# Last rows of a hybrid layer: one block added by ScalarE and GpSimd, three scaled by them and stored by GpSimd

## Chip, cores and metric

The kernel runs on one core of a Trainium2 chip. The metric is the device time of one execution in microseconds (us). The median of three runs before the change is 1481.96 us.

## What is computed

One inference step of a layer: a projected hybrid mixer (a state-space branch and a sparse attention branch), then a hierarchical mixture of experts with two of 32 experts for each of 640 tokens, then a final RMSNorm. The end of it, which the change concerns:

```python
def rmsnorm(x, g):
    xf = x.astype(jnp.float32)
    y = xf * lax.rsqrt(jnp.mean(xf * xf, axis=-1, keepdims=True) + EPS)
    return (y * g.astype(jnp.float32)).astype(x.dtype)

# moe_sublayer: top_w are the weights of the two experts of a token
    combine = jnp.sum(jax.nn.one_hot(eid, N_EXPERTS, dtype=f32) * top_w[..., None], axis=1)
    for e in range(N_EXPERTS):
        he = jax.nn.silu(h @ w1[e]) * (h @ w3[e])
        y = y + combine[:, e:e + 1] * (he @ w2[e]).astype(f32)
    return x + y.astype(x.dtype)

    y_prompt = rmsnorm(xp, norm_final_g)      # 512 rows
    y_sample = rmsnorm(xs, norm_final_g)      # 128 rows
```

## The kernel before

The 640 tokens are five blocks ("tiles") of 128 rows, 1024 float32 columns each. Tiles 0 to 3 are the prompt, tile 4 the samples (SMP is 4, NT is 5). The layer is one long program for each engine, with semaphores between them. The experts run one after the other; for each, GpSimd scatters the rows of the result to the DRAM tensor `y_rows` (L1149), so that each token has its two expert rows there.

The tail begins when the four scatter semaphores have arrived (L975 to L977, `final_sp`). It has a function for each engine:

- `final_sp` (L729), SyncE: ten loads of 512 KB, the two expert rows of each tile, into `ypart` (a view of the weight ring `wring`), in the order of the tiles (L733). Then for each tile, when `fin_ready` says so, a store of `sums[:, tt, :]` to the output (L738). At the end it waits for all five stores.
- `final_dve` (L755), VectorE: for each tile two adds, `sums = ypart0 * wk0 + x1` (L783) and `sums = ypart1 * wk1 + sums` (L785), where `wk` holds a token's two expert weights and `x1` its residual row. The second waits for the first (`link`). The tiles go in the groups FINAL = (0, 1), (2, 3), (4). For each group VectorE makes variances from the sums of squares (L792), and `scaled` takes ScalarE's square root, its reciprocal and a Newton step (L769 to L773, five linked instructions on two columns or one), and then multiplies each tile by its scale and by `fin_row`, the norm's gain broadcast over the partitions (L775). The chain of a group and its multiplies stand behind the adds of the next group.
- `final_act` (L743), ScalarE: a square with a row sum for each tile (L748) into `ssq`, and for each group a square root (L751).

In profiles `sums` has the name hT, `ypart` wring, the squares' output oT; `x1` and `fin_row` lie in arena. GpSimd does nothing in this tail. Each engine takes its queue in the order written. A second copy of the tail (r = 1) stands in a branch that runs only when the experts' rows don't fit into their 64 slots each; it did not run in the profiled execution.

Of the kernel before, what the change touches and what calls it, by code (L numbers as in the profile page):

```python
# [15 lines left out]
ALU = mybir.AluOpType  # L16
# [277 lines left out]
def hybrid_layer(nc, x_prompt, x_sample, cache_k, cache_v, cache_kidx, state_conv, state_ssm,  # L294
# [44 lines left out]
    with ExitStack() as ctx:  # L339
# [167 lines left out]
        squares_out = oTf.rearrange("p (t d) -> p t d", t=NT)  # L507
        nothing = ssq[:, 5, 7:8]
        fin_row = arena[:, 4 * D:5 * D]
# [186 lines left out]
        def wait_chunk(pe, key):  # L696
# [14 lines left out]
            "t_full", "t_read", "up_full", "silu_ready", "he_ready", "heT_full", "heT_ready",  # L711
            "dn_full", "dn_read", "fin_ready", "y_filled", "y_written", "parts_added", "last_chain")}
        w13_loaded = [sem(f"w13_loaded{i}") for i in range(XS)]
# [15 lines left out]
        def final_sp(sp, r):  # L729

            for tt in range(NT):
                for c in range(2):
                    sp.dma_start(ypart[:, tt, c, :], y_full[c * T + tt * P:c * T + (tt + 1) * P, :]) \  # L733
                        .then_inc(tile_loaded[tt], 16)
            for tt in range(NT):
                sp.wait_ge(S["fin_ready"], r * NT + tt + 1)
                dst = y_prompt[0, tt * P:(tt + 1) * P, :] if tt < SMP else y_sample.rearrange("b q d -> (b q) d")
                sp.dma_start(dst, sums[:, tt, :]).then_inc(S["y_written"], 16)  # L738
            sp.wait_ge(S["y_written"], 16 * NT * (r + 1))

        FINAL = ((0, 2), (2, 4), (4, 5))

        def final_act(act, r):  # L743

            for a, b in FINAL:
                for tt in range(a, b):
                    act.wait_ge(S["parts_added"], r * NT + tt + 1)
                    nc.scalar.activation(squares_out[:, tt, :], sums[:, tt, :], ACT.Square, accum_out=ssq[:, 4, tt:tt + 1]) \  # L748
                        .then_inc(S["row_squares"], 1)
                act.wait_ge(S["row_var"], 2 * NT + len(FINAL) * r + FINAL.index((a, b)) + 1)  # L750
                nc.scalar.activation(ssq[:, 5, a:b], ssq[:, 4, a:b], ACT.Sqrt).then_inc(S["row_std"], 1)  # L751

        final_links = [0]

        def final_dve(dve, r):  # L755
            stt, tt_, ts_ = nc.vector.scalar_tensor_tensor, nc.vector.tensor_tensor, nc.vector.tensor_scalar

            def link(ins):

                final_links[0] += 1  # L760
                ins.then_inc(S["last_chain"], 1)
                dve.wait_ge(S["last_chain"], final_links[0])

            def scaled(i):

                a, b = FINAL[i]
                v, q, t = ssq[:, 4, a:b], ssq[:, 5, a:b], ssq[:, 2, a:b]
                dve.wait_ge(S["row_std"], 2 * NT + len(FINAL) * r + i + 1)
                link(nc.vector.reciprocal(q, q))  # L769
                link(tt_(t, q, q, ALU.mult))  # L770
                link(tt_(t, t, v, ALU.mult))
                link(ts_(t, t, -0.5, 1.5, ALU.mult, ALU.add))
                link(tt_(q, q, t, ALU.mult))  # L773
                for tt in range(a, b):
                    stt(out=sums[:, tt, :], in0=sums[:, tt, :], scalar=ssq[:, 5, tt:tt + 1], in1=fin_row, op0=ALU.mult,  # L775
                        op1=ALU.mult).then_inc(S["fin_ready"], 1)

            dve.wait_ge(S["fin_loaded"], 16)
            for i in range(len(FINAL) + 1):
                if i < len(FINAL):  # L780
                    for tt in range(*FINAL[i]):
                        dve.wait_ge(tile_loaded[tt], 32 + 32 * (r + 1))
                        link(stt(out=sums[:, tt, :], in0=ypart[:, tt, 0, :], scalar=wk[:, 0, tt:tt + 1],  # L783
                                 in1=x1[:, tt, :], op0=ALU.mult, op1=ALU.add))
                        stt(out=sums[:, tt, :], in0=ypart[:, tt, 1, :], scalar=wk[:, 1, tt:tt + 1],  # L785
                            in1=sums[:, tt, :], op0=ALU.mult, op1=ALU.add).then_inc(S["parts_added"], 1)
                if i > 0:
                    scaled(i - 1)
                if i < len(FINAL):
                    a, b = FINAL[i]  # L790
                    dve.wait_ge(S["row_squares"], 2 * NT + r * NT + b)
                    ts_(ssq[:, 4, a:b], ssq[:, 4, a:b], 1.0 / D, EPS, ALU.mult, ALU.add).then_inc(S["row_var"], 1)  # L792

# [187 lines left out]
        def _(pool):  # L981
            n = [0]

# [169 lines left out]
            for i in range(RS):  # L1153
                pool.wait_ge(scattered[i], 16 * NE // RS)
        def ssd_pe(pe, g, turn):
            mm = nc.tensor.matmul
# [1359 lines left out]
        def _(dve):  # L2516
            n = [0]
            tt_ = nc.vector.tensor_tensor
# [274 lines left out]
        with nc.If(needed > 0):  # L2793
# [81 lines left out]
            with nc.Block() as block:  # L2875
                @block.sync
                def _(sp):
                    final_sp(sp, 1)

                @block.scalar  # L2880
                def _(act):
                    final_act(act, 1)
# [32 lines left out]
```

## Time and profile before

| | us |
|---|---|
| median of 3 runs | 1481.96 |
| lowest, highest | 1479.64, 1481.99 |
| the profiled execution, its own time | 1481.5 |
| its span | 1480.0 |
| TensorE busy | 1350.8 (91%) |
| VectorE busy | 789.6 (53%) |
| ScalarE busy | 493.7 (33%) |
| GpSimd busy | 234.5 (16%) |

The span is the time from the first to the last event of the profiled execution, and busy times are shares of it. They are averages over stages with different limits, so what the last stage waits for is read from rows of that stage alone.

### The profile page before, as it was taken

Reading aid. Unit: us, or ns where it says so; the run is one execution under the profiler, and the core shown is the slowest. Engines: PE = TensorE matmul, PEld = TensorE weight load, DVE = VectorE, ACT = ScalarE, POOL = GpSimd, SP = SyncE. Lnnn points to the kernel's source line nnn. Section 1 sums busy time; section 2 is a strip of 40 time slices with the busy share of each in tenths; the row PEclk is TensorE's granted clock in tenths of the full one; section 3 lists DMA queues with packets and bytes.
Section 4 is the critical chain, followed back from the end, with each engine's and each line's share of the span. In section 5 each row is a group of like instructions: output and inputs, shape, how many; then the busy total and the mean of one; then the engine's idle time right before and its main releaser. Section 6 shows DMA issues by size and latency. Waiting matters only on the chain.

```text
span 1480.0 us, 19513 instructions
## 1 busy us (share of the span) xinstructions
PE 1350.8 (91%) x7218; PEld 912.2 (62%) x7218; DVE 789.6 (53%) x1707; ACT 493.7 (33%) x1155; POOL 234.5 (16%) x334
## 2 busy tenths in 40 slices
PE   7999999999999999998988999999999889778880
PEld 5555666666767767775667777777755545445540
DVE  4258988898899898997645511111114522111105
ACT  2153144655575565437756320000001201111112
POOL 2000000321221231224700000000000033222210
PEclk9999999999999999998999999999999889989995
DMA  8412425335435434435056443133042499999965
GB/s 266 127 36 52 144 86 144 126 107 142 140 94 156 128 120 129 124 123 129 2 116 155 173 122 111 24 113 115 0 182 120 163 350 413 416 415 416 414 275 220
DMA packets 148177, 247.47 MB, mean 167 GB/s; under 512 B 39540, under 2 KB 106852, under 8 KB 139156
## 3 DMA queue, kind: packets, MB, share of 16 engines
q1 hardware_dynamic: 137012, 215.10, 43.6%
q0 software_dynamic: 11072, 31.12, 6.0%
q8 instruction: 59, 0.97, 0.3%
q14 instruction: 34, 0.28, 0.1%
HBM read 216.50 MB, written 36.88 MB: 171 GB/s over the span
## 4 chain that ended last, share of the span: by engine, by line
PE 61%; DVE 9%; ACT 4%; issue 3%; DMA 1%; SPq 0%; DVEq 0%; POOLq 0%; ACTq 0%
PE psum L669 17%; PE psum L1434 14%; PE psum L1701 9%; PE psum L1601 5%; PE psum L1438 5%; PE psum L1717 4%; PE psum L1385 1%; PE psum L1325 1%; ACT arena L1937 1%; PE psum L1337 1%; DVE arena L2613 1%; PE psum L1370 1%; DVE ssq L2612 1%; DVE arena L2756 1%; DVE arena L2220 1%
## 5 line engine op out<-in xcount | busy, mean ns | idle before, releaser
L669 PE MATMUL psum<-hT,wring 128*128 128x320 f32 x1024 | 289.1, 435 | 2.6 <-ACT wring L645 2.2
L669 PEld LDWEIGHTS psum<-hT,wring 128*128 128x128 f32 x1024 | 192.6, 190 | 85.7 <-ACT wring L645 5.3
L669 PE MATMUL psum<-wring 128*128 128x320 f32 x768 | 217.4, 433 | 0.0
L669 PEld LDWEIGHTS psum<-wring 128*128 128x128 f32 x768 | 145.8, 190 | 61.3 <-ACT wring L645 0.8
L1438 PE MATMUL psum<-ident,arena 128*128 128x128 f32 (+3 forms) x950 | 138.4, 285 | 28.9 <-ACT arena L1937 11.9
L1438 PEld LDWEIGHTS psum<-ident,arena 128*128 128x128 f32 (+3 forms) x950 | 105.9, 143 | 81.5 <-issue 54.8
L1434 PE MATMUL psum<-arena,wring 128*128 128x320 f32 x512 | 138.1, 431 | 0.0
L1434 PEld LDWEIGHTS psum<-arena,wring 128*128 128x128 f32 x512 | 96.6, 189 | 41.2
L1701 PE MATMUL psum<-wring,arena 128*64 128x256 f32 x608 | 86.0, 446 | 24.2 <-issue 20.6
L645 ACT ACTIVATE wring<-psum 128x320 f32<-128x320 f32 (+2 forms) x140 | 50.0, 379 | 168.6 <-PE psum L669 168.0
L1937 ACT ACTIVATE arena<-psum 128x512 f32<-128x512 f32 (+8 forms) x155 | 73.1, 520 | 69.9 <-PE psum L1438 43.5
L2763 DVE TENSOR_TENSOR arena<-psum,arena 128x128 f32<-128x128 f32 x32 | 9.3, 292 | 160.6 <-ACT arena L2094 157.3
L1701 PEld LDWEIGHTS psum<-wring,arena 128*64 128x64 f32 x608 | 55.6, 161 | 50.1 <-issue 29.4
L2083 ACT ACTIVATE arena<-arena 128x1024 f32<-128x1024 f32 x5 | 5.3, 1057 | 232.3 <-DVE arena L2709 232.3
L2128 DVE SCALAR_TENSOR_TENSOR arena<-arena,pc 128x664 f32<-128x664 f32 x72 | 74.2, 1031 | 2.6
L2690 DVE TENSOR_TENSOR arena<-psum,arena 128x320 f32<-128x320 f32 x16 | 7.9, 492 | 119.0 <-PE psum L1434 119.0
L1128 POOL DMA_DIRECT2D x_rows<-arena x5 | 2.7, 546 | 431.5 <-ACT arena L2087 431.5
L1434 PE MATMUL psum<-oT,wring 128*128 128x320 f32 x256 | 69.2, 432 | 0.0
L2094 ACT ACTIVATE arena<-psum 128x128 f32<-128x128 f32 x32 | 8.9, 277 | 177.6 <-PE psum L1701 174.4
L2612 DVE MAX8 ssq<-arena 128x8 f32<-128x1040 f32 (+3 forms) x80 | 66.5, 831 | 1.8
L2613 DVE MATCH_REPLACE8 arena<-ssq,arena 128x1040 f32<-128x1040 f32 (+3 forms) x80 | 65.2, 816 | 0.0
L1149 POOL DMA_INDIRECT y_rows<-arena,slot_row x32 | 32.4, 1011 | 183.9 <-ACT arena L2102 152.7
(344 smaller groups left out, 1993.1 us busy)
## 6 DMA issues: line engine op xcount, KB each, us to landing
wring<-in_w SPq DMA_DIRECT2D x38, 1024.0 KB
arena<-in_w SPq DMA_DIRECT2D x32, 1024.0 KB
wring<-in_w_in SPq DMA_DIRECT2D x25, 1024.0 KB, 5.5
oT<-in_w SPq DMA_DIRECT2D x14, 1024.0 KB
hT<-in_w SPq DMA_DIRECT2D x12, 1024.0 KB
arena<-a_rows SPq DMA_DIRECT2D x20, 512.0 KB, 4.0
arena<-in_state_ssm SPq DMA_DIRECT2D x16, 512.0 KB, 7.3
out<-arena POOLq DMA_DIRECT2D x16, 512.0 KB, 3.9
```

Of the source, the lines that this page charges most:

```text
L645: ins = nc.scalar.activation(v, bank(key + (n,))[:, a:b], ACT.Copy)
L669: ins = nc.tensor.matmul(o[:, 0:TH], wt[:, k, :], rows[:, k, :], start=n in (1, 5, 2) and k == 0, stop=k == 3, skip_group_check=True)
L1149: pool.indirect_dma_start(y_rows[:, :], bass.IndirectOffsetOnAxis(ap=slot_row[:, e:e + 1], axis=0), ysl[:, e % RS, :], None, bounds_check= ...
L1434: ins = mm(out, chunk[:, k, m0:m0 + m], rhs(k), start=first and k == 0, stop=last and k == ks - 1)
L1438: return nc.tensor.transpose(out, in_, ident[0:rows, 0:rows])
L1601: ins = mm(o, mrg[:, k, t * P:(t + 1) * P], ws[n][:, k, :], start=k == 0, stop=k == KD - 1)
L1701: ins = mm(pbank(2 + e % 2)[h * SLOTS:(h + 1) * SLOTS, 0:FF].rearrange("p (c f) -> p c f", c=2), hgT[:, e % 2, k, :], w13[e % XS][:, :, k, ...
L1717: ins = mm(pbank(4 + e % 2)[m * SLOTS:(m + 1) * SLOTS, :], heT[:, e % 2, k, :], w2s[e % XS][:, k, HD2 * m:HD2 * (m + 1)], start=k == 0, st ...
L1937: release(fn(out, in_, ACT.Copy), key)
L2128: ins = stt(out=a, in0=r[:, w:w + 664], scalar=cw_col[:, w, ct:ct + 1], in1=a, op0=ALU.mult, op1=ALU.add)
L2612: link(nc.vector.max(top8, scores))
L2613: link(nc.vector.match_replace(scores, top8, scores, TAKEN))
```

## The change

The load order of the tiles becomes 0, 2, 1, 3, 4. Tile 2 is summed without VectorE: ScalarE scales its two expert blocks in place by the tokens' weights, and GpSimd adds the first to `x1` and the second to that. The final multiply of tiles 0, 1 and 2 is split: ScalarE multiplies by the row's scale, GpSimd by `fin_row`, and GpSimd stores those three tiles from its own DMA queue. VectorE keeps the adds of tiles 0, 1, 3 and 4, all chains, and the final multiply of tiles 3 and 4, which SyncE stores. Variances and chains are set between the first and second add of a later tile. ScalarE takes a square root of a constant ahead of the tail, which puts the table load there.

```diff
         def final_sp(sp, r):
-            for tt in range(NT):
+            for tt in (0, POOL_TILE, 1, 3, 4):
                 for c in range(2):
                     sp.dma_start(ypart[:, tt, c, :], y_full[c * T + tt * P:c * T + (tt + 1) * P, :]) \
                         .then_inc(tile_loaded[tt], 16)
-            for tt in range(NT):
-                sp.wait_ge(S["fin_ready"], r * NT + tt + 1)
+            for i, tt in enumerate((3, SMP)):
+                sp.wait_ge(S["fin_ready"], 2 * r + i + 1)
...
+        POOL_TILE = 2
+
+        def final_pool(pool, r, link):
+            done = NT + 5 * r
+            pool.wait_ge(S["hx_scaled"], done + 1)
+            link(nc.gpsimd.tensor_tensor(sums[:, POOL_TILE, :], ypart[:, POOL_TILE, 0, :], x1[:, POOL_TILE, :], ALU.add))
+            pool.wait_ge(S["hx_scaled"], done + 2)
+            nc.gpsimd.tensor_tensor(sums[:, POOL_TILE, :], ypart[:, POOL_TILE, 1, :], sums[:, POOL_TILE, :], ALU.add) \
+                .then_inc(S["pool_parts"], 1)
+            pool.wait_ge(S["fin_loaded"], 16)
+            for tt in range(3):
+                pool.wait_ge(S["hx_scaled"], done + 2 + tt + 1)
+                link(nc.gpsimd.tensor_tensor(sums[:, tt, :], sums[:, tt, :], fin_row, ALU.mult))
+                pool.dma_start(y_prompt[0, tt * P:(tt + 1) * P, :], sums[:, tt, :]).then_inc(xn_stored[tt], 16)
+            for i in range(3):
+                pool.wait_ge(xn_stored[i], 16 * len(range(i, NT, 3)) + 16 * (r + 1))
...
+            parts = r * (NT - 1)
+            act.wait_ge(consts, 3)
+            nc.scalar.activation(root_table, ones[:, 0:1], ACT.Sqrt)
+            squares(0, S["parts_added"], parts + 1)
+            act.wait_ge(tile_loaded[POOL_TILE], 32 + 32 * (r + 1))
+            for c in range(2):
+                part = ypart[:, POOL_TILE, c, :]
+                nc.scalar.activation(part, part, ACT.Copy, scale=wk[:, c, POOL_TILE:POOL_TILE + 1]).then_inc(S["hx_scaled"], 1)
+            squares(1, S["parts_added"], parts + 2)
+            roots(0)
+            squares(POOL_TILE, S["pool_parts"], r + 1)
+            scaled(0, (0,))
+            squares(3, S["parts_added"], parts + 3)
+            scaled(0, (1,))
+            roots(1)
+            squares(4, S["parts_added"], parts + 4)
+            roots(2)
+            scaled(1, (POOL_TILE,))
...
             dve.wait_ge(S["fin_loaded"], 16)
+            for tt in (0, 1):
+                first(tt)
+                second(tt)
+            first(3)
+            variances(0)
+            second(3)
+            scaled(0)
+            first(4)
+            variances(1)
+            second(4)
+            scaled(1)
+            finished(3)
+            variances(2)
+            scaled(2)
+            finished(4)
```

Here `first` and `second` are the two adds of a tile as before, `variances(i)` and VectorE's `scaled(i)` the former variance and chain of group i without its multiplies, `finished` the former final multiply. ScalarE's `scaled(i, tiles)` waits for VectorE's chain i (`scale_ready`) and multiplies the tiles by their row scales; `hx_scaled` counts ScalarE's five scalings for GpSimd.

VectorE's queue in the tail before, from the first add to the first final multiply. A row is a line, an operation, what it writes and reads, and the semaphores that it waits for:

```order
L783 SCALAR_TENSOR_TENSOR hT<-wring,wk,arena 128x1024 [waits tile_loaded1]
L785 SCALAR_TENSOR_TENSOR hT<-wring,wk,hT 128x1024 [waits last_chain]
L792 TENSOR_SCALAR ssq<-ssq 128x2 [waits row_squares]
L783 SCALAR_TENSOR_TENSOR hT<-wring,wk,arena 128x1024 [waits tile_loaded2]
L785 SCALAR_TENSOR_TENSOR hT<-wring,wk,hT 128x1024 [waits last_chain]
L783 SCALAR_TENSOR_TENSOR hT<-wring,wk,arena 128x1024 [waits tile_loaded3]
L785 SCALAR_TENSOR_TENSOR hT<-wring,wk,hT 128x1024 [waits last_chain]
L769 RECIPROCAL ssq<-ssq 128x2 [waits row_std]
```

Four adds stand between the first variances and the first chain. The same stretch of VectorE's queue in the change:

```order
L837 SCALAR_TENSOR_TENSOR hT<-wring,wk,arena 128x1024 [waits tile_loaded1]
L842 SCALAR_TENSOR_TENSOR hT<-wring,wk,hT 128x1024 [waits dve_chain]
L837 SCALAR_TENSOR_TENSOR hT<-wring,wk,arena 128x1024 [waits tile_loaded3]
L849 TENSOR_SCALAR ssq<-ssq 128x2 [waits row_squares,dve_chain]
L842 SCALAR_TENSOR_TENSOR hT<-wring,wk,hT 128x1024
L818 RECIPROCAL ssq<-ssq 128x2 [waits row_std]
```

The two adds of tile 2 are gone, the variances stand between the adds of tile 3, and one add stands between variance and chain where four did.

GpSimd's queue after its last scatter in the change, where before it had nothing:

```order
L750 TENSOR_TENSOR hT<-wring,arena 128x1024 [waits scattered3,scattered2,hx_scaled,scattered1,scattered0]
L752 TENSOR_TENSOR hT<-wring,hT 128x1024 [waits hx_scaled,pool_chain]
L757 TENSOR_TENSOR hT<-hT,arena 128x1024 [waits hx_scaled,fin_loaded]
L758 DMA out<-hT 128x1024 [waits pool_chain]
L757 TENSOR_TENSOR hT<-hT,arena 128x1024 [waits hx_scaled]
```

Every pass there waits for a scaling on ScalarE, and every store for its pass. Two further pairs of pass and store follow in the same way.

ScalarE's queue in the change from the square of tile 1 to the last scaling; the square of tile 0 and the two scalings of tile 2's blocks stand ahead of it:

```order
L767 ACTIVATE oT,ssq<-hT 128x1024 [waits parts_added]
L774 ACTIVATE ssq<-ssq 128x2 [waits row_var]
L767 ACTIVATE oT,ssq<-hT 128x1024 [waits pool_parts]
L780 ACTIVATE hT<-hT,ssq 128x1024 [waits scale_ready]
L767 ACTIVATE oT,ssq<-hT 128x1024 [waits parts_added]
L780 ACTIVATE hT<-hT,ssq 128x1024 [waits scale_ready]
L774 ACTIVATE ssq<-ssq 128x2 [waits row_var]
L767 ACTIVATE oT,ssq<-hT 128x1024 [waits parts_added]
L774 ACTIVATE ssq<-ssq 128x1 [waits row_var]
L780 ACTIVATE hT<-hT,ssq 128x1024 [waits scale_ready]
```

The last row, the scaling of tile 2, stands behind the third root.

## Rows read from the trace of the kernel before

**Rows 1.** The page: the span, and busy time of each engine.

```profile
span 1480.0 us, 19513 instructions
PE 1350.8 (91%) x7218; PEld 912.2 (62%) x7218; DVE 789.6 (53%) x1707; ACT 493.7 (33%) x1155; POOL 234.5 (16%) x334
```

**Rows 2.** Windows of the end: us, then busy time and instructions of each engine.

```profile
1447.00:1452.40 5.40, 0.00 (x0) 0.00 (x0) 0.00 (x0) 0.00 (x0) 0.00 (x0) 0.50 0.81 287
1452.40:1476.00 23.60, 0.00 (x0) 0.00 (x0) 21.29 (x33) 7.64 (x14) 0.00 (x0) 0.50 0.61 245
```

**Rows 3.** Chain of waits that ended last: start us, us, what.

```profile
1447.47 4.84 DMA wring<-y_rows
```

**Rows 4.** Timeline of VectorE in the tail: start us, us, engine, line, operation.

```profile
1452.42 1.28 DVE L783 SCALAR_TENSOR_TENSOR hT<-wring,wk,arena 128x1024 f32<-128x1024 f32 x1 [12.82 <-DMA wring<-y_rows]
...
1454.94 1.28 DVE L783 SCALAR_TENSOR_TENSOR hT<-wring,wk,arena 128x1024 f32<-128x1024 f32 x1
...
1463.87 0.16 DVE L769 RECIPROCAL ssq<-ssq 128x2 f32<-128x2 f32 x1
...
1464.85 2.48 DVE L775 SCALAR_TENSOR_TENSOR hT<-hT,ssq,arena 128x1024 f32<-128x1024 f32 x2
...
1474.61 1.28 DVE L775 SCALAR_TENSOR_TENSOR hT<-hT,ssq,arena 128x1024 f32<-128x1024 f32 x1
```

**Rows 5.** Timeline of ScalarE in the tail.

```profile
1455.06 1.06 ACT L748 ACTIVATE oT<-hT 128x1024 f32<-128x1024 f32 x1 [11.17 <-DVE hT L785]
1456.02 0.18 ACT L748 ACTIVATION_READ_ACCUMULATOR oT<-hT 128x1 f32 x1
...
1458.74 1.28 ACT L751 ACT_TABLE_LOAD   x1
```

**Rows 6.** Lines 733 (loads) and 738 (stores): issues, and time from issue to landing.

```profile
L733 SPq DMA_DIRECT2D wring<-y_rows x10: 326/436/738, 1447.1 to 1451.6; - x10
...
DMA to landing us min/median/max: 3.9/7.5/10.9
L738 SPq DMA_DIRECT2D out<-hT x5: 332/333/338, 1466.2 to 1475.9; - x5
...
DMA to landing us min/median/max: 2.6/2.7/2.7
```

**Rows 7.** GpSimd and VectorE at 311 and 629 us; line 1044 as a whole.

```profile
311.65 1.83 POOL L1044 TENSOR_TENSOR arena<-arena 128x640 f32<-128x640 f32 x1 [1.88 <-ACT arena L1881]
310.69 0.91 DVE L2128 SCALAR_TENSOR_TENSOR arena<-arena,pc 128x664 f32<-128x664 f32 x1
312.11 2.08 DVE L2128 SCALAR_TENSOR_TENSOR arena<-arena,pc 128x664 f32<-128x664 f32 x1
314.23 1.84 DVE L2128 SCALAR_TENSOR_TENSOR arena<-arena,pc 128x664 f32<-128x664 f32 x1
629.12 1.65 POOL L1044 TENSOR_TENSOR arena<-arena 128x640 f32<-128x640 f32 x1
629.62 1.69 DVE L682 TENSOR_TENSOR wring<-wring 128x512 f32<-128x512 f32 x1
L1044 POOL TENSOR_TENSOR arena<-arena x15: 1312/1802/1832, 311.6 to 630.8; 128x640 f32<-128x640 f32 x15
```

**Rows 8.** Groups of GpSimd by shape: busy us, mean ns, idle before.

```profile
L1123 POOL TENSOR_TENSOR arena<-arena 128x512 f32<-128x512 f32 x16 | 16.1, 1039 | 4.5 <-DVE arena L2344 4.5
L1123 POOL TENSOR_TENSOR arena<-arena 128x128 f32<-128x128 f32 x16 | 6.0, 398 | 40.3 <-DVE arena L2344 40.3
```

**Rows 9.** Two groups of ScalarE by shape; L1887 has a scale per row.

```profile
L1887 ACT ACTIVATE oT<-oT,pc 128x640 f32<-128x640 f32 x16 | 11.9, 818 | 0.0
L1881 ACT ACTIVATE arena<-oT 128x1280 f32<-128x1280 f32 x8 | 9.7, 1261 | 0.0
```

**Rows 10.** Line 1128, stores of a tile by GpSimd: ns min/median/max, and landing.

```profile
L1128 POOL DMA_DIRECT2D x_rows<-arena x5: 531/531/603, 1115.6 to 1174.9; - x5
...
DMA to landing us min/median/max: 2.9/2.9/8.7
```

More of the change, by code:

```diff
@@ L507, in hybrid_layer @@
         squares_out = oTf.rearrange("p (t d) -> p t d", t=NT)
-        nothing = ssq[:, 5, 7:8]
+        nothing, root_table = ssq[:, 5, 7:8], ssq[:, 5, 6:7]
         fin_row = arena[:, 4 * D:5 * D]
@@ L741, in hybrid_layer @@
+            for i in range(3):
+                sp.wait_ge(xn_stored[i], 16 * len(range(i, NT, 3)) + 16 * (r + 1))
         FINAL = ((0, 2), (2, 4), (4, 5))
-        def final_act(act, r):
[L745 to L750, printed above, removed]
-                nc.scalar.activation(ssq[:, 5, a:b], ssq[:, 4, a:b], ACT.Sqrt).then_inc(S["row_std"], 1)
@@ L753, in hybrid_layer @@
-        final_links = [0]
+        POOL_TILE = 2
[11 more added lines that the diff above has]
+                pool.dma_start(y_prompt[0, tt * P:(tt + 1) * P, :], sums[:, tt, :]).then_inc(xn_stored[tt], 16)
+            for i in range(3):
+                pool.wait_ge(xn_stored[i], 16 * len(range(i, NT, 3)) + 16 * (r + 1))
@@ new lines, in final_act, with squares, roots, scaled @@
+        def final_act(act, r):
+            def squares(tt, sem_, count):
+                act.wait_ge(sem_, count)
+                nc.scalar.activation(squares_out[:, tt, :], sums[:, tt, :], ACT.Square, accum_out=ssq[:, 4, tt:tt + 1]) \
+                    .then_inc(S["row_squares"], 1)
+            def roots(i):
+                a, b = FINAL[i]
+                act.wait_ge(S["row_var"], 2 * NT + len(FINAL) * r + i + 1)
+                nc.scalar.activation(ssq[:, 5, a:b], ssq[:, 4, a:b], ACT.Sqrt).then_inc(S["row_std"], 1)
+            def scaled(i, tiles):
+                act.wait_ge(S["scale_ready"], NT + 2 * r + i + 1)
+                for tt in tiles:
+                    nc.scalar.activation(sums[:, tt, :], sums[:, tt, :], ACT.Copy, scale=ssq[:, 5, tt:tt + 1]) \
+                        .then_inc(S["hx_scaled"], 1)
+            parts = r * (NT - 1)
[5 more added lines that the diff above has]
+                part = ypart[:, POOL_TILE, c, :]
+                nc.scalar.activation(part, part, ACT.Copy, scale=wk[:, c, POOL_TILE:POOL_TILE + 1])                     .then_inc(S["hx_scaled"], 1)
+            squares(1, S["parts_added"], parts + 2)
[8 more added lines that the diff above has]
+            scaled(1, (POOL_TILE,))
@@ L755, in final_dve @@
+        dve_links, pool_links = [0], [0]
         def final_dve(dve, r):
@@ L758, in link @@
             def link(ins):
-                final_links[0] += 1
-                ins.then_inc(S["last_chain"], 1)
-                dve.wait_ge(S["last_chain"], final_links[0])
+                dve_links[0] += 1
+                ins.then_inc(dve_chain, 1)
+                dve.wait_ge(dve_chain, dve_links[0])
             def scaled(i):
@@ L772, in scaled @@
                 link(ts_(t, t, -0.5, 1.5, ALU.mult, ALU.add))
[L773 to L776, printed above, removed]
-            dve.wait_ge(S["fin_loaded"], 16)
[L779 to L792, printed above, removed]
@@ new lines, in scaled, with finished, first @@
+                last = tt_(q, q, t, ALU.mult)
+                if i < 2:
+                    last.then_inc(S["scale_ready"], 1)
+                    dve.wait_ge(S["scale_ready"], NT + 2 * r + i + 1)
+                else:
+                    link(last)
+            def finished(tt):
+                stt(out=sums[:, tt, :], in0=sums[:, tt, :], scalar=ssq[:, 5, tt:tt + 1], in1=fin_row, op0=ALU.mult,
+                    op1=ALU.mult).then_inc(S["fin_ready"], 1)
+            def first(tt):
+                dve.wait_ge(tile_loaded[tt], 32 + 32 * (r + 1))
+                link(stt(out=sums[:, tt, :], in0=ypart[:, tt, 0, :], scalar=wk[:, 0, tt:tt + 1],
+                         in1=x1[:, tt, :], op0=ALU.mult, op1=ALU.add))
@@ new lines, in second, with variances @@
+            def second(tt):
+                stt(out=sums[:, tt, :], in0=ypart[:, tt, 1, :], scalar=wk[:, 1, tt:tt + 1],
+                    in1=sums[:, tt, :], op0=ALU.mult, op1=ALU.add).then_inc(S["parts_added"], 1)
+            def variances(i):
+                a, b = FINAL[i]
+                dve.wait_ge(S["row_squares"], 2 * NT + r * NT + b)
+                ts_(ssq[:, 4, a:b], ssq[:, 4, a:b], 1.0 / D, EPS, ALU.mult, ALU.add).then_inc(S["row_var"], 1)
+            dve.wait_ge(S["fin_loaded"], 16)
@@ L981, in _ @@
         def _(pool):
-            n = [0]
+            n = pool_links
             def link(ins):
@@ L2878, in _, with link @@
                     final_sp(sp, 1)
+                @block.gpsimd
+                def _(pool):
+                    def link(ins):
+                        pool_links[0] += 1
+                        ins.then_inc(pool_chain, 1)
+                        pool.wait_ge(pool_chain, pool_links[0])
+                    final_pool(pool, 1, link)
                 @block.scalar
```

7 lines of the change are left out of this document (4 added, 3 removed).

## The prediction

> **What bounds the kernel now.** I began with the page: TensorE is busy for 91% of the 1480.0 us span [rows 1], but the change touches none of its work, so the question is what stands after it. The windows over the end show that: from 1447 us TensorE does nothing, and from 1452.4 to 1476 VectorE is busy for 21.29 of 23.6 us, ScalarE for 7.64 and GpSimd for none [rows 2]. The chain of waits says what comes just before: the first loads take 4.84 us from 1447.47 [rows 3], and they are not touched. So the whole price lies in the 27.6 us from the first landing (1452.4) to the end, of which VectorE's queue is the bound: 15 passes over 128x1024 at 1.28 us (started 1.2 to 1.3 apart), three chains of five short links (0.98 us from 1463.87 to 1464.85), then the last store. The last pass ends at 1474.61 + 1.28 = 1475.89 [rows 4], its store lands 2.65 us after its issue [rows 6], at 1478.6, and the span ends 1.4 us later. Whatever ends last in the changed tail gets the same 1.4 us.
>
> **Landings, unchanged in number.** The ten loads land between 1447.1 + 3.9 = 1451.0 and 1451.6 + 10.9 = 1462.5 [rows 6], 1.27 us apart, so the five tiles of the load order are complete at about 1452.4, 1454.9, 1457.4, 1460.0 and 1462.5. The second add in VectorE's queue bears this out: it starts at 1454.94 [rows 4]. In the new load order tile 2 takes the second place and tile 1 the third. VectorE, done with tile 0 at 1455.0, now idles until 1457.4: 2.4 us that it did not lose before. ScalarE and GpSimd get tile 2 at 1454.9 instead.
>
> **Removed.** VectorE loses two adds (tile 2) and three scalings (tiles 0 to 2): 5 x 1.24 = 6.2 us, by the 2.48 us for two in a row [rows 4]. The chain for tiles 2 and 3 now stands behind an add, so its wait for a square is partly covered. The table load of 1.28 us before the first square root [rows 5] is moved ahead of the landings, where ScalarE idles for 11.17 us until 1455.06 [rows 5]; it stood beside adds before too, so it is worth little by itself.
>
> **Added on ScalarE.** Five copies with a scale per row over 1024 columns. A contiguous one of 640 columns takes 818 ns; without a scale from memory 1280 columns take 1261 [rows 9] and 1024 take 1.06 us [rows 5], a slope of 0.80 ns. So I take 818 + 384 x 0.80 = 1.13 us each, 5.6 in all. ScalarE stays under 60% busy, but its queue is in order and three of these copies stand on the way of other steps.
>
> **Added on GpSimd.** Five elementwise passes over 1024 columns with two inputs in SBUF, and three stores. The trace has no such pass of 1024 columns. Of the rows, 128 columns take 398 ns and 512 take 1039, a slope of 1.67 ns [rows 8]; 640 columns with two full inputs take 1312 ns at the least [rows 7]. I take 1312 + 384 x 1.67 = 1.95 us. Ends: 1.9 (from the 512 row) and 2.1 (640 scaled by 1.6). The stores cost 0.53 us of GpSimd each and land 2.9 us after they start [rows 10], against 2.65 on SyncE's queue. For the hand-over from pass to store, which no row shows alone, I take 0.2 us (0 to 0.4).
>
> **What decides: they don't run side by side.** Here I read rows of an earlier stage where the same two kinds of instruction meet. Alone, VectorE's pass over 664 columns takes 0.91 us; begun at 312.11 while GpSimd works, it takes 2.08, and the next 1.84. GpSimd's pass of 640 columns takes 1.83 in place of 1.31 [rows 7]. The ends show the pattern: GpSimd 313.48, VectorE 314.19, so VectorE got only 0.71 us after GpSimd let go; GpSimd then finishes 1.17 later, and so on. One pair costs 1.88 us, nearly the sum of both. It is not a matter of the tensor: a pass on the weight ring takes 1.69 us beside a GpSimd pass on another tensor [rows 7]. Every add and every final scaling on VectorE in this tail has two SBUF inputs. So I price a held pass by 0.71 + 360 x 1.04 ns = 1.08 us for VectorE and 1.17 + 384 x 1.67 ns = 1.81 us for GpSimd, strictly in turns.
>
> [...]
>
> **The new tail, step by step** (times in us of the profiled span; a hand-over between engines, 0.1 at most, is in them; the sixth digit is only carried along).
> 1. VectorE adds tile 0 until 1455.0. ScalarE squares it until 1456.2, then scales tile 2's two blocks until 1457.4 and 1458.4.
> 2. GpSimd's first add runs 1457.5 to 1459.4. VectorE's first add for tile 1, ready at the same moment, ends 1459.4 + 1.08 = 1460.5. GpSimd's second takes its turn until 1462.3, VectorE's second until 1463.4. Free of each other they would end at 1461.4 and 1460.1: VectorE is 3.3 us late.
> 3. VectorE's first add for tile 3 until 1464.6, squares of tile 1 until 1464.6, variances 1464.8, root 1465.05, second add 1466.0, chain until 1466.9, first add of tile 4 until 1468.2.
> 4. ScalarE: squares of tile 2 until 1466.2, scaling of tile 0 1468.1, squares of tile 3 1469.1, scaling of tile 1 1470.3, root 1470.4.
> 5. GpSimd multiplies tile 0 from 1468.2 to 1470.15. The second add of tile 4, ready at 1469.3, waits for it and ends at 1471.2. GpSimd issues the store until 1470.9, multiplies tile 1 behind VectorE's add until 1473.0; the products inside VectorE's chain, which also have two SBUF inputs, wait for that, and the chain ends at 1473.7 and not 1472.2.
> 6. Final scaling of tile 3 until 1475.0, variance, root 1475.3. ScalarE scales tile 2 only now, until 1476.5: its scale has been there since 1473.7, but the last root stands ahead of it in the queue, and that waits for a variance behind the scaling of tile 3.
> 7. VectorE's last chain ends at 1476.3, its final scaling at 1477.6. GpSimd's last multiply is behind it and ends at 1477.6 + 1.81 = 1479.4. Store: 0.2 + 2.9, landed 1482.5. End of span 1482.5 + 1.4 = 1483.9. The other order of the last two ends at much the same time, 1483.7, by VectorE's own store.
>
> Before: 1480.0. The sum is +3.9 us. VectorE's own end moves from 1475.9 to 1477.6, +1.7: 6.2 removed, against 2.4 idle for the load order and 5.5 held by GpSimd (3.3 in step 2, 0.7 in the add and 1.5 in the chain of step 5); its waits for ScalarE stay near the 1.5 that it had. Behind it now stand a GpSimd pass, +1.8, and a store that lands 0.4 later than SyncE's. The profiled execution took 1481.5, so it becomes 1485.4; the median of before is 0.5 above it, inside the 2.35 that its three runs differ by. I forecast **1485.5 us**. With 1.9 to 2.1 us for a GpSimd pass, alone, the same walk gives +3.7 to +4.7.
>
> **Rivals.**
> A. *The engines overlap after all* (other side). Same walk with no turns: tile 1 added at 1460.1, chain 0 at 1463.6, final scaling of tile 3 at 1469.4, last multiply 1473.0, landed 1476.1, span 1477.5: -2.5 us, 1479.0. It decides from the point where a held pass costs VectorE less than about 0.7 us in place of 1.8 (2.5 of the 6.4 us between the two walks, taken as even). For it: GpSimd has five passes only, and VectorE waits at times into which they could fall. Against: every meeting in rows 7 is paid nearly in full, and here each engine has a pass ready at the moment the other starts. Chance 0.12, with the half-way cases in it.
> B. *Only long passes are held.* If the chain's products of two columns slip past GpSimd's pass, step 5 loses 0.9 us: +3.0, 1484.5. The trace shows no such meeting. Chance 0.2.
> C. *GpSimd passes are dearer*, 2.25 us alone (2.1 held), as two full inputs might be: +5.3, 1486.8. Chance 0.15.
> D. *The order on ScalarE costs more*, or a store on GpSimd's queue lands as late as the 8.7 us of one row [rows 10]. That one shared the DMA with weight loads, which this tail has not; up to +9. Chance 0.03.
> E. My forecast as it stands, within half a us: 0.5.
>
> **How the numbers follow.** About 0.2%, 3 us, is what a measurement of this kernel can tell from no change. From a median of 1482.0 the bound of slower lies at 1484.9. E and C are past it, for the most part, B straddles it from below, A is within 0.2% for two thirds and faster for one third, since its -2.5 is short of 3. With a microsecond of scatter in the medians: slower 0.60, same 0.33, faster 0.07. The range 1481.0 to 1488.0 takes in B, C and the ends of the GpSimd price; the core of A and most of D are left out, under 0.2.
>
> **What would show it.** VectorE's adds for tile 1 and the second of tile 4 should last 1.9 to 3.0 us and not 1.28, GpSimd's passes 1.95 to 2.9. GpSimd's first add should start at 1457.5, VectorE's first pass of tile 1 not before 1457.4. The last instruction should be a store by GpSimd at about 1479.6. Passes at 1.28 beside GpSimd's would refute the turns and give rival A; a chain finished within 1.0 us while a multiply runs gives B; unopposed GpSimd passes over 2.1 us give C.

## The result, and the profile after

The changed kernel takes 1494.22 us (median of 4 runs, 1492.16 to 1497.55) against 1481.65 (4 runs, 1479.64 to 1481.99). The ratio is 1.0098 with a 95% interval of 1.0078 to 1.0117: 12.6 us slower. The forecast was 1485.5, in a range from 1481.0 to 1488.0. The direction was right, the size was not, and the range missed.

The profiled execution has a span of 1493.4 us. Its last scatter starts at 1445.30, in the kernel before at 1444.66. That start lies between 1441.37 (e9) and 1446.24 (e5) in the traces of this case, so from here on I compare the stretch **from the last scatter's start to the end of the span**: 1480.0 - 1444.66 = 35.3 us before, 1493.4 - 1445.30 = 48.1 after, +12.7.

These rows of the timeline of the tail after are to be set against [rows 4] and [rows 7] (start us, us, engine, line, operation, idle time before and what ended it):

```profile
1452.49 1.28 DVE L837 SCALAR_TENSOR_TENSOR hT<-wring,wk,arena 128x1024 f32<-128x1024 f32 x1 [12.24 <-DMA wring<-y_rows]
...
1457.49 2.34 POOL L750 TENSOR_TENSOR hT<-wring,arena 128x1024 f32<-128x1024 f32 x1 [11.21 <-ACT wring L790]
1457.58 3.34 DVE L837 SCALAR_TENSOR_TENSOR hT<-wring,wk,arena 128x1024 f32<-128x1024 f32 x1 [2.49 <-DMA wring<-y_rows]
1459.91 3.20 POOL L752 TENSOR_TENSOR hT<-wring,hT 128x1024 f32<-128x1024 f32 x1
1460.95 3.25 DVE L842 SCALAR_TENSOR_TENSOR hT<-wring,wk,hT 128x1024 f32<-128x1024 f32 x1
...
1469.03 2.36 POOL L757 TENSOR_TENSOR hT<-hT,arena 128x1024 f32<-128x1024 f32 x1 [5.92 <-ACT hT L780]
...
1470.04 1.38 DVE L849 TENSOR_SCALAR ssq<-ssq 128x2 f32<-128x2 f32 x1 [1.01 <-ACT oT L767]
...
1472.71 2.12 DVE L819 TENSOR_TENSOR ssq<-ssq 128x2 f32<-128x2 f32 x1
...
1478.05 1.28 DVE L831 SCALAR_TENSOR_TENSOR hT<-hT,ssq,arena 128x1024 f32<-128x1024 f32 x1
1478.17 3.36 POOL L757 TENSOR_TENSOR hT<-hT,arena 128x1024 f32<-128x1024 f32 x1 [2.46 <-ACT hT L780]
1481.83 0.57 POOL L758 DMA_DIRECT2D out<-hT  x1 [0.30 <-POOL hT L757]
```

The rows show two things. The engines take turns, as forecast: VectorE's adds of tile 1 last 3.34 and 3.25 us and not 1.28, and even a product over two columns (L819) lasts 2.12 us, where the same instruction takes 0.16 alone, at 1466.95. And a GpSimd pass with VectorE out of its way lasts 2.34 us, not the 1.95 of my sum.

But the last store is issued at 1481.83 and lands 3.0 us later, at 1484.8. The span ends at 1493.4. Before, 1.4 us lay between the last landing and the end; now it is 8.6. The line on which all engines meet at the end of the program's main block (2861 after, 2785 before) shows what stands there. Among the rows is a DRAIN of GpSimd's queue. Each row is an operation of an engine's queue, with ns min/median/max, then its first and last start:

```profile
L2861 POOLq COMPARE_BRANCH  x1: 33/33/33, 1484.9 to 1484.9; - x1
L2861 SPq DRAIN  x1: 7/7/7, 1485.0 to 1485.0; - x1
L2861 POOLq DRAIN  x1: 7093/7093/7093, 1485.0 to 1485.0; - x1
...
L2861 SPq EVENT_SEMAPHORE  x1: 17/17/17, 1492.3 to 1492.3; - x1
```

GpSimd drains its queue for 7.09 us, and SyncE, long ready, gets past the barrier (the point where all engines wait for each other) only behind it, at 1492.3. In the kernel before the same instruction is there:

```profile
L2785 POOLq DRAIN  x1: 6848/6848/6848, 1447.3 to 1447.3; - x1
```

It took 6.85 us there too, but began at 1447.3, beside the loads, and was over by 1454.1. The waits of SyncE's queue in the kernel after show the same hole and give it the wrong name (PEq is TensorE's queue, whose own drain was over at 1444.0):

```profile
SPq L2861 <- PEq L2861: 7.3, 1, 7.3
```

### The profile page after: what moved, and what is told of

It is laid out like the page before. It is cut to its first block, busy times and chain, and to the rows that moved or that the text cites. A ratio compares the mean times of both kernels' runs of the same rounds, so it can differ in the third digit from the quotient of the medians.

```text
span 1493.4 us, 19527 instructions
## 1 busy us (share of the span) xinstructions
PE 1347.3 (90%) x7218; PEld 909.7 (61%) x7218; DVE 790.5 (53%) x1702; ACT 498.8 (33%) x1161; POOL 249.7 (17%) x342
## 3 DMA queue, kind: packets, MB, share of 16 engines
q1 hardware_dynamic: 136580, 213.53, 42.9%
q0 software_dynamic: 11504, 32.70, 6.2%
## 4 chain that ended last, share of the span: by engine, by line
PE 60%; DVE 9%; ACT 4%; issue 3%; DMA 1%; POOL 0%; SPq 0%; ACTq 0%; DVEq 0%; POOLq 0%
PE psum L669 17%; PE psum L1510 14%; PE psum L1777 9%; PE psum L1677 5%; PE psum L1514 4%; PE psum L1793 4%; PE psum L1461 1%; ACT arena L2013 1%; PE psum L1413 1%; PE psum L1401 1%; DVE arena L2689 1%; PE psum L1446 1%; DVE ssq L2688 1%; DVE arena L2296 1%; DVE arena L2832 1%
## 5 line engine op out<-in xcount | busy, mean ns | idle before, releaser
L1510 PEld LDWEIGHTS psum<-arena,wring 128*128 128x128 f32 x512 | 96.6, 189 | 41.2
L1777 PE MATMUL psum<-wring,arena 128*64 128x256 f32 x608 | 77.9, 414 | 21.8 <-issue 16.3
L1777 PEld LDWEIGHTS psum<-wring,arena 128*64 128x64 f32 x608 | 51.1, 149 | 44.2 <-issue 23.6
```

What stands on the lines that cost most here:

```text
L1510: ins = mm(out, chunk[:, k, m0:m0 + m], rhs(k), start=first and k == 0, stop=last and k == ks - 1)
L1777: ins = mm(pbank(2 + e % 2)[h * SLOTS:(h + 1) * SLOTS, 0:FF].rearrange("p (c f) -> p c f", c=2), hgT[:, e % 2, k, :], w13[e % XS][:, :, k, ...
```

## The experiments

The theory after the comparison: of +12.7 us, some 7 are the drain, which the change moves from an idle stretch onto the end (theory D), and the rest is VectorE and GpSimd in turns, with a dearer pass than I had priced. The rival for the first part (S): the 7 us come with stores issued by GpSimd, or with the way in which their landing is reported.

### e1: the kernel before, with GpSimd late

```diff
             for i in range(RS):
                 pool.wait_ge(scattered[i], 16 * NE // RS)
+            pool.wait_ge(S["y_written"], 16 * NT)
```

> The kernel before, with one wait added: GpSimd's last act before the end of the block is to wait for the five stores. Theory D (a fixed drain of GpSimd's queue at the block's end, 6.8 to 7.1 us in both traces, hidden before because it began at 1447.3, bare after because it began at 1485.0): the drain begins at about 1478.6 and takes 7 us, the span goes from 1480.0 to about 1487. Rival S (the 7 us belong to the three stores that GpSimd issued in the changed tail): no such store here, the drain is short (0.2 us, as at the start of the program) and the span stays at 1480.

The stretch is 42.0 us (35.3 before), the time 1486.65 in one run (median of before in the same series 1481.53). The line of the block's end in e1:

```profile
L2786 POOLq DRAIN  x1: 6848/6848/6848, 1476.9 to 1476.9; - x1
```

One wait, no work, no GpSimd store in the tail, and +6.7 us. The drain took the same 6.848 us as before. Theory D holds and S falls, for this part.

### e2: the change, with SyncE's stores

```diff
-            for i, tt in enumerate((3, SMP)):
-                sp.wait_ge(S["fin_ready"], 2 * r + i + 1)
+            for i, tt in enumerate((0, 1, 3, SMP, 2)):
+                if tt < 3:
+                    sp.wait_ge(S["pool_parts"], 4 * r + tt + 2)
+                else:
+                    sp.wait_ge(S["fin_ready"], 2 * r + i - 1)
...
-                link(nc.gpsimd.tensor_tensor(sums[:, tt, :], sums[:, tt, :], fin_row, ALU.mult))
-                pool.dma_start(y_prompt[0, tt * P:(tt + 1) * P, :], sums[:, tt, :]).then_inc(xn_stored[tt], 16)
+                nc.gpsimd.tensor_tensor(sums[:, tt, :], sums[:, tt, :], fin_row, ALU.mult).then_inc(S["pool_parts"], 1)
...
```

(The waits for the stores, and the count for which ScalarE waits before the square of tile 2, change with it.)

> The changed kernel, with the stores of tiles 0 to 2 issued by SyncE and not by GpSimd. Theory D: the drain begins at the end of GpSimd's last pass (1481.5) and takes 7 us all the same, span about 1490, against 1493.4. Rival S: the drain is short, the end is the last store's landing at 1484.3 plus 1.4, span about 1485.7.

The stretch is 44.8 us. The drain now stands behind the last pass, which ends at 1480.5:

```profile
L2859 POOLq DRAIN  x1: 10275/10275/10275, 1477.1 to 1477.1; - x1
```

It is counted from 1477.1, where the last pass begins, and ends at 1487.4, 6.9 us after the pass. So the drain is paid with no GpSimd store in the tail at all; what the stretch gained, 3.2 us, is about the 3.0 us of the last store's landing, now beside the drain.

### e3: the change, without the drain

```diff
-        block = main.enter_context(nc.Block())
+        block = main.enter_context(nc.Block(no_gpsimd_drain=True))
```

> The changed kernel, with no GpSimd drain at the end of the main block. Every transfer of GpSimd's own queue is waited for by its semaphore before. Theory D: the 7.1 us between the last landing and the barrier go, span 1493.4 - 7.1 = 1486.3, and what is left against the kernel before (1480.0) is 6 us: 0.7 of an earlier start, the rest VectorE and GpSimd in turns and the order of the tail. Rival: something else holds the barrier (the landing of stores on GpSimd's queue being reported late), and the span stays within 1 us of 1493.

What the argument does is in the trace of e3. Line 2861, the block's end, has drains of TensorE's queue (1.98 us, from 1440.6), of ScalarE's (1.27, from 1475.6), of VectorE's (1.33, from 1476.9) and of SyncE's (0.007, at 1483.8), nearly as long as in the changed kernel (1.98, 1.27, 1.32 and 0.007), and none of GpSimd's. GpSimd's semaphore events on that line stand at 1483.9 and 1484.0; in the changed kernel they stand at 1492.2, behind its drain of 7.09 us.

1486.48 us (5 runs) against 1481.53 (8 runs), ratio 1.0036 (1.0022 to 1.0051). The stretch is 41.3 us, 6.8 shorter than with the drain and 5.9 longer than before. The last store lands at 1483.6 and the span ends 1.6 us later, against 1.4 before and 8.6 with the drain. The drain is 6.8 of the 12.7 us; 5.9 are left for the tail itself.

### e9 and e11: what the length of a drain goes by

e9 is e2 with a drain of GpSimd's own right after the last scatter has landed; e11 is the change itself, with the same line.

```diff
             for i in range(RS):
                 pool.wait_ge(scattered[i], 16 * NE // RS)
+            pool.drain()
             final_pool(pool, 0, link)
```

> The changed kernel with SyncE's stores (as e2), and a drain of GpSimd's queue of its own right after the last scatter has landed (1447), where GpSimd has nothing to do until 1457. If a drain takes its 6.9 us whatever has gone before, the one at the end takes them again and the span is as in e2, 1488 to 1490. If it takes them only for transfers that GpSimd has issued since the last drain, the second takes 0.2 us, and the span is 1483 to 1485.

> The changed kernel with its own stores by GpSimd, and a drain of GpSimd's queue right after the last scatter has landed, where GpSimd idles. In e9 the second drain took 0.1 us with no transfer of GpSimd's between the two. Here there are three stores. If a drain costs a fixed 6.9 us as soon as there was any such transfer, the end has it again and the stretch from the last scatter to the end is 48 us as in the changed kernel. If it costs by the number of transfers since the last drain (141 in the kernel before for 6.85 us, 0.05 each; 7.09 with three more), it takes 0.2 to 0.5 us and the stretch is about 41.5.

The drains in e9 (lines 1227 and 2860), then those in e11 (1229 and 2862):

```profile
L1227 POOLq DRAIN  x1: 6848/6848/6848, 1443.8 to 1443.8; - x1
L2860 POOLq DRAIN  x1: 3477/3477/3477, 1474.9 to 1474.9; - x1
```

```profile
L1229 POOLq DRAIN  x1: 6848/6848/6848, 1448.1 to 1448.1; - x1
L2862 POOLq DRAIN  x1: 287/287/287, 1485.4 to 1485.4; - x1
```

In e9 the second is counted from before the last pass, which ends at 1478.3; the drain is over 0.1 us behind it. With nothing transferred by GpSimd since the first drain, the second costs nothing. In e11, with three stores between, it costs 0.29 us. The early one takes 6.848 us in both, as in the kernel before and in e1, after the same 141 transfers of GpSimd's queue. So the drain is no fixed sum: it goes by what GpSimd's queue has transferred since the last one.

By what measure is less clear. The 141 transfers come to 0.05 us each, but three more make the 6.848 us to 7.093, which is 0.08 each, and cost 0.29 by themselves. The page counts the packets of that queue (packets, MB, share of the DMA engines' time), in the kernel before and in the one after:

```profile
q0 software_dynamic: 11072, 31.12, 6.0%
q0 software_dynamic: 11504, 32.70, 6.2%
```

The three stores are 432 packets; SyncE's queue has as many fewer (137012 and 136580). By packets the two prices are nearly the same: 6.848 us / 11072 = 0.62 ns each before, and 0.245 us / 432 = 0.57 for what the stores add. No run varied the one without the other, so this is a fit and not shown.

One line of code gives back the 6.8 us: e9's stretch is 40.9, e11's 41.2. In time, by one run each and in different series, e9 took 1483.90 against 1490.15 for e2, and e11 1488.50 against 1494.22 for the change.

### e4 and e10: the price of a GpSimd pass

Both are the kernel before with passes on free rows, while VectorE idles. e4 has a fourth pass, of 640 columns in place, that is not shown in its edit.

```diff
+            for n_ in (1024, 640, 512):
+                link(nc.gpsimd.tensor_tensor(rout[:, 0:n_], rin[:, 0:n_], rin[:, 1024:1024 + n_], ALU.add))
```

```diff
+            link(nc.gpsimd.tensor_tensor(rout[:, 0:640], rout[:, 0:640], rin[:, 1024:1664], ALU.add))
+            link(nc.gpsimd.tensor_tensor(rout[:, 0:640], rin[:, 0:640], count[:, 0:1].broadcast_to([P, 640]), ALU.mult))
+            link(nc.gpsimd.tensor_tensor(rout[:, 0:640], rin[:, 0:640], rin[:, 1056:1696], ALU.add))
```

> The kernel before, with four GpSimd passes put where VectorE idles (1447 to 1452), on rows that nothing reads after: adds of 1024, 640 and 512 columns with two separate inputs, then one of 640 in place. Price as predicted: 1.95, 1.31, 1.04 us. Price as seen in the changed tail (2.34 and 2.36 for 1024 columns with VectorE not in the way): 2.3, about 1.5, about 1.25. If only 1024 is dear, the form or the place of the operands matters, not the number of columns. Time of the kernel unchanged within 0.5 us, the drain being hidden still.

> The kernel before, with three GpSimd passes of 640 columns while VectorE idles: in place, with one column broadcast as second input, and with two inputs whose distance is not a round 4096 bytes. e4 gave 1.53 us for two separate inputs, the rows of before 1.31 (line 1044, in place) and, on the line of line 1123, 1.25 for the broadcast form. If the form sets the price, in place is 1.31 and the broadcast 1.25; if the distance does, the third is 1.31; if all three take 1.53, the cheap row of before has a reason that stands in neither.

GpSimd's timeline in e4:

```profile
1446.13 2.34 POOL L1157 TENSOR_TENSOR arena<-arena 128x1024 f32<-128x1024 f32 x1 [1.54 <-DMA y_rows<-arena,slot_row]
...
1448.54 1.53 POOL L1157 TENSOR_TENSOR arena<-arena 128x640 f32<-128x640 f32 x1
...
1450.15 1.26 POOL L1157 TENSOR_TENSOR arena<-arena 128x512 f32<-128x512 f32 x1
...
1451.49 2.39 POOL L1158 TENSOR_TENSOR arena<-arena 128x640 f32<-128x640 f32 x1
```

VectorE's first adds in e4:

```profile
1450.83 1.67 DVE L783 SCALAR_TENSOR_TENSOR hT<-wring,wk,arena 128x1024 f32<-128x1024 f32 x1 [12.28 <-DMA wring<-y_rows]
1452.53 2.44 DVE L785 SCALAR_TENSOR_TENSOR hT<-wring,wk,hT 128x1024 f32<-128x1024 f32 x1
```

GpSimd's timeline in e10:

```profile
1448.64 1.53 POOL L1156 TENSOR_TENSOR arena<-arena 128x640 f32<-128x640 f32 x1 [1.54 <-DMA y_rows<-arena,slot_row]
...
1450.24 1.25 POOL L1157 TENSOR_TENSOR arena<-arena,count 128x640 f32<-128x640 f32 x1
...
1451.58 1.53 POOL L1158 TENSOR_TENSOR arena<-arena 128x640 f32<-128x640 f32 x1
```

Two full inputs cost (2.34 - 1.26) / 512 = 2.11 ns a column. For 640 columns the pass took 1.53 us in each form that was tried: in place (e10), and with the second input 1024 columns (e4) or 1056 columns (e10) behind the first. A broadcast second input makes the pass cheaper, 1.25 us for 640 columns, which is the 1.67 ns of [rows 8]. My slope was that of the broadcast form. The measured 2.34 us for 1024 columns stands against my 1.95. The fourth pass of e4 lasted 2.39 us because it took its turn: VectorE's first add ends at 1452.50, and the pass 1.38 us behind it, at 1453.88. That is the 1.53 us of e10 less the 0.15 by which a held pass is shorter (2.34 and 2.19 for 1024 columns). VectorE's second add, begun at 1452.53, ends 1.09 us behind the pass.

What stays open is line 1044. It has two full inputs too, and yet its passes of 640 columns are cheaper: 1.31 us for the one that wasn't held, and the others end 1.17 to 1.18 us behind VectorE's release (one of them 1.40), where e4's ends 1.38 behind it. It is the price of that line and not of one stray row, and neither in place nor the distance of the inputs gave it again in e4 or e10.

### e5: the change without the drain, GpSimd's passes cut to 64 columns

```diff
-            link(nc.gpsimd.tensor_tensor(sums[:, POOL_TILE, :], ypart[:, POOL_TILE, 0, :], x1[:, POOL_TILE, :], ALU.add))
+            link(nc.gpsimd.tensor_tensor(sums[:, POOL_TILE, 0:64], ypart[:, POOL_TILE, 0, 0:64], x1[:, POOL_TILE, 0:64], ALU.add))
```

and in the same way the other add and the three multiplies.

> The changed kernel without the drain (as e3), and GpSimd's five passes cut to the first 64 of 1024 columns; the other columns of tiles 0 to 2 lack the last multiply, those of tile 2 the sum too. Waits, order and stores are the same. If VectorE and GpSimd stand in turns for whole passes, VectorE's adds of tile 1 go from 3.34 and 3.25 us back to 1.3, and the stretch from the last scatter to the end is 8 to 9 us shorter than in e3 (about 32 against 41). If VectorE was late for another reason (the load order, the chains between the adds), its adds stay above 2 us and the stretch shrinks by the last pass alone, 2 us.

The stretch is 32.9 us against 41.3 in e3, 8.4 shorter. The timeline of e5:

```profile
1458.75 0.32 POOL L750 TENSOR_TENSOR hT<-wring,arena 128x64 f32<-128x64 f32 x1 [11.53 <-ACT wring L790]
1458.79 1.36 DVE L837 SCALAR_TENSOR_TENSOR hT<-wring,wk,arena 128x1024 f32<-128x1024 f32 x1 [2.44 <-DMA wring<-y_rows]
1459.76 0.57 POOL L752 TENSOR_TENSOR hT<-wring,hT 128x64 f32<-128x64 f32 x1 [0.69 <-ACT wring L790]
1460.18 1.28 DVE L842 SCALAR_TENSOR_TENSOR hT<-wring,wk,hT 128x1024 f32<-128x1024 f32 x1
...
1472.27 1.35 POOL L757 TENSOR_TENSOR hT<-hT,arena 128x64 f32<-128x64 f32 x1 [2.53 <-ACT hT L780]
```

VectorE's adds are back at 1.36 and 1.28 us. The last line is the test turned round: a GpSimd pass of 64 columns lasts 1.35 us, for it waits for VectorE's last pass, which ends at 1473.44, and ends 0.18 us behind it. The lateness is the length of the passes, not the order of the tail. And with the passes' length (and the drain) nearly gone, the rearranged tail is 2.4 us shorter than before: that is about the whole gain that this arrangement could have, for 8.4 of price.

### e6: the load order alone

```diff
-            for tt in range(NT):
+            for tt in (0, 2, 1, 3, 4):
                 for c in range(2):
```

(in the kernel before, on the loads only)

> The kernel before, with the tiles loaded in the order 0, 2, 1, 3, 4 and nothing else. VectorE's first add of tile 1 waits for the third tile: its idle time before it goes from nothing to 2.4 us, and the stretch from the last scatter to the end from 35.3 to 37.7. Rival: VectorE takes back 1.2 of it, because its wait for the square of tile 1 is hidden by something else: 36.5.

The stretch is 37.8 us, +2.4. VectorE's timeline in e6:

```profile
1457.19 1.28 DVE L783 SCALAR_TENSOR_TENSOR hT<-wring,wk,arena 128x1024 f32<-128x1024 f32 x1 [2.73 <-DMA wring<-y_rows]
...
1461.01 0.17 DVE L792 TENSOR_SCALAR ssq<-ssq 128x2 f32<-128x2 f32 x1 [1.22 <-ACT oT L748]
```

The idle time is there and nothing takes it back: VectorE still waits 1.22 us for the square.

### x1: only VectorE's order

```diff
-        FINAL = ((0, 2), (2, 4), (4, 5))
+        FINAL = ((0, 2), (2, 5))
...
+            act.wait_ge(consts, 3)
+            nc.scalar.activation(ssq[:, 5, 6:7], ones[:, 0:1], ACT.Sqrt)
...
+            first(0)
+            second(0)
+            first(1)
+            second(1)
+            first(2)
+            variances(0)
+            second(2)
+            scaled(0)
+            first(3)
+            second(3)
+            first(4)
+            second(4)
+            finished(0)
+            finished(1)
+            variances(1)
+            scaled(1)
+            finished(2)
+            finished(3)
+            finished(4)
```

(The old loop over the groups, which goes, and the small functions are not shown.)

> The kernel before, with nothing given to GpSimd or ScalarE: only VectorE's order is changed. Tiles 0 and 1 are one group, 2 to 4 the other (two chains for three), the first variances stand between the adds of tile 2, and the last ones behind the final scaling of tiles 0 and 1; the table load is ahead of the tail. VectorE loses 1.2 us of waiting for a square, a chain of 1.0 and keeps all 15 passes: its end moves from 1475.9 to 1473.7, the time from 1481.5 to 1479.3 (ratio 0.9985). Rival: the last three stores of 512 KB stand behind each other at 1.27 us each, and half of it is given back.

1479.10 us (11 runs) against 1481.60 (15 runs), ratio 0.9985 (0.9976 to 0.9995). The forecast was 0.9985 too; with an interval that wide the last digit is luck. So x1 is faster than the kernel before, and than the change. The stretch is 34.2 us. Its window over the tail has 20.50 us of VectorE in 22.3, with all 15 passes still its own:

```profile
1452.70:1475.00 22.30, 0.00 (x0) 0.00 (x0) 20.50 (x27) 6.16 (x12) 0.00 (x0) 0.50 0.63 249
```

The stretch alone gained 1.2 us, and in this execution VectorE waited 0.89 us for the second tile, for which it did not wait before; the medians differ by 2.5. The rival of stores that queue up did not show: from VectorE's last pass to the end of the span are 4.2 us, 4.1 before. How the gain splits between one chain less and the waits that were filled was not tried.

### e7: x1, with tile 2's sum given to ScalarE and GpSimd

(The edit against x1. ScalarE's two scalings of tile 2's blocks, as in the change, are not shown.)

```diff
-            first(2)
-            variances(0)
-            second(2)
+            variances(0)
             scaled(0)
...
+        def final_pool(pool, r, link):
+            pool.wait_ge(S["hx_scaled"], NT + 2 * r + 1)
+            link(nc.gpsimd.tensor_tensor(sums[:, 2, :], ypart[:, 2, 0, :], x1[:, 2, :], ALU.add))
+            pool.wait_ge(S["hx_scaled"], NT + 2 * r + 2)
+            nc.gpsimd.tensor_tensor(sums[:, 2, :], ypart[:, 2, 1, :], sums[:, 2, :], ALU.add) \
+                .then_inc(S["last_chain"], 1)
```

> x1 with one tile's sum given away as in the change: ScalarE scales the two blocks of tile 2, GpSimd adds them, VectorE has 13 passes and not 15; loads in the natural order, all final scalings on VectorE, all stores on SyncE, and the drain begins early enough to be hidden. VectorE is spared 2.5 us. If a GpSimd pass of 1024 columns holds VectorE for 2.2 us, two of them cost it up to 4.4, less what falls into its waits, and the stretch from the last scatter to the end is 35.5 to 36 against 34.2 in x1. If the passes fell into VectorE's waits, it would be 32.5 to 33, the fastest of all.

The stretch is 36.7 us, 2.5 longer than x1 with two passes fewer on VectorE, and 0.7 beyond what I expected. The timeline of e7:

```profile
1457.31 0.17 DVE L808 TENSOR_SCALAR ssq<-ssq 128x2 f32<-128x2 f32 x1 [1.22 <-ACT oT L758]
...
1457.75 0.17 DVE L787 RECIPROCAL ssq<-ssq 128x2 f32<-128x2 f32 x1 [0.27 <-ACT ssq L761]
...
1458.93 3.29 POOL L766 TENSOR_TENSOR hT<-wring,arena 128x1024 f32<-128x1024 f32 x1 [15.06 <-ACT wring L752]
1460.06 3.24 DVE L801 SCALAR_TENSOR_TENSOR hT<-wring,wk,hT 128x1024 f32<-128x1024 f32 x1
1462.30 3.21 POOL L768 TENSOR_TENSOR hT<-wring,hT 128x1024 f32<-128x1024 f32 x1
1463.23 3.36 DVE L796 SCALAR_TENSOR_TENSOR hT<-wring,wk,arena 128x1024 f32<-128x1024 f32 x1
```

VectorE is held for 2.0 and 2.1 us to be spared two passes of 1.24. Here the drain is hidden (it is over at 1472.4) and the load order natural, and the exchange loses 4.0 - 2.5 = 1.5 us. The stretch grew by 2.5, though, and the rest has another cause. With tile 2's adds gone, nothing stands between the square of tile 1 and its variance, and VectorE waits 1.22 us for the square and 0.27 for the root, which x1 had filled with its own adds. That is the part that I had not expected.

## Why the prediction missed, by its own steps

**The end.** "Whatever ends last in the changed tail gets the same 1.4 us." This step failed, and with it 6.8 of the 8.8 us by which the stretch was longer than forecast (+12.7 against +3.9). The 1.4 us hold only while every engine has reached the end of its queue before. GpSimd's end has a drain of 6.85 us in it, which was hidden from 1447.3 on, and the change keeps GpSimd busy until the last landing, so 7.09 us stand bare behind it. The row was in the trace of before, on the line of the block's end. The timeline shows work and the view of the waits names releasers; neither prints a drain. I costed the instructions that the change adds and not what stands behind them on the same queue. No rival had it. Without the drain, e3's 1486.48 us lies inside the forecast's range, so the direction was not luck.

**The price of a GpSimd pass.** This term was too small, and it is the other 2.0 of the 8.8 us. It was 1.95 us (1.81 held); it measured 2.34 to 2.36 (2.2 held, by the 2.19 between VectorE's end at 1460.92 and the second pass's end at 1463.11 in the first rows of after). Put into the same walk, 2.2 us held gives +5.8, and e3 measured +5.9. So the mechanism was right and the size was off; rival C, at +5.3, was the right one for this part. No row stood behind its 2.25 us, which was a supposition; the runs showed 2.34 to 2.36. The rows of line 1044 were the nearest by form and are cheaper than the same number of columns in e4 and e10, for a reason that stays open; the slope came from a broadcast form.

**The turns.** Right, in every meeting of instructions with two inputs in SBUF: e5 shows them by taking the length away, e7 without the rest of the change. Rival A (overlap) is refuted. Rival B (short products slip through) too: the product of two columns lasted 2.12 us and the variances 1.38, the latter with one input in SBUF and not foreseen. The product of two columns ended at 1474.83, 0.02 us behind GpSimd's pass (1474.81), and VectorE's first add of tile 1 at 1460.92, 1.09 us behind GpSimd's (1459.83), near the 1.08 of the forecast. That a short product is held too was my estimate in step 5; none of [rows 7] shows such a meeting. Not every short instruction waits, though: in the kernel before, two reciprocals with one input in SBUF, begun at 727.09, take 0.21 us together, in the middle of a GpSimd pass that lasts from 726.81 to 727.85 (L1123).

**The load order.** 2.4 us of idle time forecast, 2.49 in the trace after, +2.4 alone in e6.

**Removed work.** 6.2 us for five passes: e5, with the passes' length nearly gone, is 2.4 us under the kernel before. The walk gives 3.3: the scaling of tile 3 until 1469.4 as in rival A, 2.6 more to VectorE's end, 0.2 for the rest of the narrow pass, 0.2 + 2.9 for the store and 1.4 for the end make 1476.7. The measured stretch is 0.9 more, mostly by the last store: it took 3.6 us to land in e5, 0.45 us behind a store of SyncE's, and not 2.9.

**Stores.** 3.0 us to landing and 0.30 between pass and store, against 2.9 and 0.2 in the sum; the late landing of rival D did not come. ScalarE's scaling: 1.13 to 1.15 us against 1.13.

**The order on ScalarE** (the scaling of tile 2 behind the third root, step 6) is in the trace as forecast, GpSimd idle for 2.46 us before its last pass. What another order would give was not tried.

## What to carry to other kernels

Before giving the last work of a block to an engine that was done early, look at what stands at the end of that engine's queue: here a GpSimd drain, 6.85 us after 141 transfers, cost nothing until the engine became late, and an explicit drain in an idle stretch took it off the path again. Don't expect GpSimd to relieve a busy VectorE where both read two inputs in SBUF: in e7 a pass of 1024 columns held VectorE for 2.0 to 2.1 us and spared it 1.24. What gained here was VectorE's own order (x1), with waits filled by its own passes and one chain less.

## What the runs showed of the hardware

- A GpSimd drain took 0.1 us with no transfer of its own since the last one, 0.29 after three stores (432 packets), 6.85 after 141 transfers (11072 packets), 7.09 after 144 (11504).
- A GpSimd pass with two full inputs costs 2.11 ns a column (e4: 1.26 us for 512, 2.34 for 1024), with a broadcast second input 1.67 [rows 8]. The passes of line 1044, with two full inputs, are cheaper: 1.31 us for 640 columns against 1.53.
- A product of VectorE over two columns, begun while a GpSimd pass of 1024 columns ran, lasted 2.12 us (2.12 in e3, 2.11 in e11) and not 0.16, and a TENSOR_SCALAR with a single SBUF input 1.38 and not 0.17. RECIPROCALs with a single SBUF input did not wait: two took 0.21 us in the middle of a GpSimd pass of 1.04.
- A GpSimd pass over 64 columns (e5) lasted 0.32 us when it did not wait and 1.35 behind a VectorE pass.
